# Retrieval keys by small instructions on PSUM, candidate sums in two batches, and 16 instead of 20 blocks of U with GpSimd's low parts

## The diff under test

The sums of candidates of heads 0 to 3 are made together after head 3 and those of heads 4 to 7 after head 7, each with ten instructions; the best pairs of a head follow three heads later, and four heads are left after the loop. For the prompt tokens the rows and columns of the pairs are no longer compared in instructions over 4096 elements in SBUF, but in 16 + 16 instructions over 256 elements, each with its first operand in PSUM; the sums over ranks now read with a stride. `UA` goes from 20 to 16 and `G0` from 3 to 4, so the stage with the groups of gates still starts at block 32. The sample tokens keep the old way.

```diff
--- before.py
+++ after.py
@@ -49,7 +49,7 @@
 UNSC = 1.0 / (SC * SC)
 
 
-UA = 20
+UA = 16
 SEGMENTS = [("glu", 16), ("wq0", 16), ("ua0", UA), ("ub0", NK - UA), ("v0", NK), ("win", 32), ("wout", 8),
             ("wq1", 16), ("ua1", UA), ("ub1", NK - UA), ("v1", NK)]
 FIRST, _n = {}, 0
@@ -1160,7 +1160,7 @@
         act3 = big[:, 0:TAIL].rearrange("p (j t) -> p j t", j=NK)
         GROUPS = TP // GT
         UBT = (NK - UA) // RING
-        G0 = 3
+        G0 = 4
         GA = UA + G0 * RING
         TRIPS, PER = 3, 4
         BODIES = GROUPS // PER
@@ -1373,10 +1373,6 @@
                 for s, v_, i_, r in lists:
                     cnt.add(vv.max_index(i_[:, 8:16], v_[:, 8:16], r))
                 cnt.wait()
-            def sums_of_head(h):
-                candidates(v, cnt, main, slice(h, 2 * PH, PH), 2)
-                cnt.wait()
-
             def pairs_of_head(h):
                 r = main
                 hs_ = [(r.cand[:, j * PH + h, :], r.rest2[j], r.sc[:, j * PH + h], r.posu[:, j * PH + h])
@@ -1400,19 +1396,24 @@
                 v.wait_ge(pss[L], b + 1)
                 best([(score[:, b, j * NK:(j + 1) * NK], main.val[:, f, j * PH + h], main.idu[:, f, j * PH + h],
                        main.rest[j]) for j in range(2)])
-                if f:
-                    sums_of_head(h)
-                    pairs_of_head(h)
+                if f and h in (PH // 2 - 1, PH - 1):
+                    candidates(v, cnt, main, (h + 1 - PH // 2, PH + h + 1 - PH // 2), PH // 2)
+                    cnt.wait()
+                if f and PH // 2 - 1 <= h < PH - 1:
+                    pairs_of_head(h - (PH // 2 - 1))
+            for h in range(PH // 2, PH):
+                pairs_of_head(h)
             return best
 
-        def candidates(v, cnt, r, which, nh):
+        def candidates(v, cnt, r, firsts, nh):
             at = 0
             for a0, na, nb in RECTS:
                 sh = [P, nh, na, nb]
-                cnt.add(nc.vector.tensor_tensor(
-                    r.cand[:, which, at:at + na * nb].rearrange("p h (a b) -> p h a b", a=na),
-                    r.val[:, 0, which, a0:a0 + na, None].to_broadcast(sh),
-                    r.val[:, 1, which, None, 0:nb].to_broadcast(sh), ALU.add))
+                for which in (slice(h, h + nh) for h in firsts):
+                    cnt.add(nc.vector.tensor_tensor(
+                        r.cand[:, which, at:at + na * nb].rearrange("p h (a b) -> p h a b", a=na),
+                        r.val[:, 0, which, a0:a0 + na, None].to_broadcast(sh),
+                        r.val[:, 1, which, None, 0:nb].to_broadcast(sh), ALU.add))
                 at += na * nb
 
         def peer_keys_dve(v, cnt, r):
@@ -1426,7 +1427,7 @@
             cnt.link(vv.tensor_copy(r.idh[:, :, :, 2:TK + 2], r.idu))
             cnt.add(vv.tensor_tensor(r.key_steps, r.idh[:, 0, :, 2:TK + 2], r.idh[:, 0, :, 1:TK + 1], ALU.subtract))
             if r is samp:
-                candidates(v, cnt, r, slice(0, nh), nh)
+                candidates(v, cnt, r, (0,), nh)
             cnt.wait()
 
         def peer_pairs_dve(v, cnt, r, L):
@@ -1479,7 +1480,35 @@
             cnt.link(past(threes, threes, RECT_AT[6]))
             cnt.add(plus(total, p_fives, RECTS[2][2]))
             cnt.link(past(p_threes, threes, RECT_AT[7]))
-            cnt.link(plus(r.row_start, p_threes, RECTS[3][2]))
+            cnt.add(plus(r.row_start, p_threes, RECTS[3][2]))
+            offsets = [0] + RECT_AT[:TK - 1]
+            for a in range(TK):
+                cnt.add(stt(out=by_rank(r, 1, a), in0=by_head(r, at), scalar=float(offsets[a]),
+                            in1=r.key_steps[:, :, a:a + 1].to_broadcast([P, r.nh, TK]), op0=ALU.is_ge, op1=ALU.mult))
+            cnt.wait()
+
+        def by_head(r, a):
+            return a.rearrange("p (h k) -> p h k", k=TK)
+
+        def by_rank(r, m, a):
+            return by_head(r, r.picked[m][:, a * r.n:(a + 1) * r.n])
+
+        def rank_sums(r, m):
+            return nc.vector.tensor_reduce(r.e12[:, m - 1], r.picked[m].rearrange("p (a n) -> p n a", a=TK), AX.X,
+                                           ALU.add)
+
+        def peer_second_main_dve(cnt, r):
+
+
+            at, column = ps[:, 0, 0:r.n], ps[:, 0, r.n:2 * r.n]
+            cnt.add(nc.vector.tensor_tensor(column, at, r.row_start, ALU.subtract))
+            cnt.link(rank_sums(r, 1))
+            for b in range(TK):
+                cnt.add(nc.vector.scalar_tensor_tensor(
+                    out=by_rank(r, 2, b), in0=by_head(r, column), scalar=float(b),
+                    in1=r.idh[:, 1, :, b + 2:b + 3].to_broadcast([P, r.nh, TK]), op0=ALU.is_equal, op1=ALU.mult))
+            cnt.wait()
+            cnt.link(rank_sums(r, 2))
 
         def peer_first_dve(v, cnt, r, L):
 
@@ -1489,13 +1518,10 @@
             pos = r.posu.rearrange("p h k -> p (h k)")
             if r is main:
                 peer_row_offset_dve(v, cnt, r, pos, L)
+                return
             L_(vv.tensor_copy(r.pos2, pos[:, :, None].to_broadcast([P, n, 2])))
             L_(vv.tensor_tensor(ranks2(r, ranks(r, r.past)), r.pos2[:, :, None, :].to_broadcast(pair),
                                 ranks2(r, starts[:, None, :].to_broadcast([P, n, TK])), ALU.is_ge))
-            if r is main:
-                L_(vv.tensor_tensor(heads(r, r.picked[1]), heads(r, r.past),
-                                    r.key_steps[:, :, None, :].to_broadcast(byhead), ALU.mult))
-                return
             cnt.add(vv.tensor_tensor(ranks(r, r.picked[0]), ranks(r, r.past), steps[:, None, :].to_broadcast([P, n, TK]),
                                      ALU.mult))
             L_(vv.tensor_tensor(heads(r, r.picked[1]), heads(r, r.past), r.key_steps[:, :, None, :].to_broadcast(byhead),
@@ -1506,6 +1532,9 @@
 
             vv = nc.vector
             L_ = cnt.link
+            if r is main:
+                peer_second_main_dve(cnt, r)
+                return
             n, pair, byhead = r.n, [P, r.n, TK // 2, 2], [P, r.nh, TK, TK]
             cnt.add(vv.tensor_tensor(r.col2, r.pos2, r.row_start[:, :, None].to_broadcast([P, n, 2]), ALU.subtract))
             L_(vv.tensor_reduce(r.e12[:, 0], ranks(r, r.picked[1]), AX.X, ALU.add))
@@ -2642,7 +2671,7 @@
                 peer_query_act(act, L)
                 peer_u_act(act, L, "ua", 0, 2)
                 peer_u_act(act, L, "ua", 2, 3, exp_at=0)
-                peer_u_act(act, L, "ua", 3, 5)
+                peer_u_act(act, L, "ua", 3, 4)
                 peer_u_act(act, L, "ub", 0, G0)
                 peer_ug_act(act, L)
                 peer_v_act(act, L)
```

## The computation

```python
q = (x @ w_q).reshape(T, 8, 256)
s1 = einsum('thd,nd->thn', q[..., :128], keys1)    # 128 keys in each half
s2 = einsum('thd,nd->thn', q[..., 128:], keys2)
v1, i1 = top_k(s1, 16); v2, i2 = top_k(s2, 16)
cand = v1[..., :, None] + v2[..., None, :]         # 16 x 16 sums
cidx = i1[..., :, None] * 128 + i2[..., None, :]
sc, pos = top_k(cand, 16)
idx = take_along_axis(cidx, pos); gate = softmax(sc)
act = gelu(einsum('tkd,td->tk', u_tab[idx], x)) * gate
out = einsum('tk,tkd->td', act, v_tab[idx])
```

## Where the time went without the edit

| | |
|---|---|
| median of 3 runs (lowest, highest) | 2006.03 us (2005.67, 2006.87) |
| the profiled execution | 2005.02 us, span 2003.3 us, mean granted clock of TensorE 0.953 |
| TensorE busy | 1854.5 us, 93% |
| VectorE busy | 1665.4 us, 83% |
| ScalarE busy | 1250.9 us, 62% |
| GpSimd busy | 422.6 us, 21% |

### Its profile

How to read it: one execution, slowest core, us unless ns; L and a number is a source line. 1 busy time by engine, 2 the same in 40 slices (tenths; PEclk the granted TensorE clock), 3 DMA queues, 4 the chain that set the end, 5 groups by cost and what they waited for, 6 DMA issues and landing times. The chain is left out here.

```text
span 2003.3 us, 48471 instructions
## 1 busy us (share of the span) xinstructions
PE 1854.5 (93%) x17692; PEld 1470.7 (73%) x17692; DVE 1665.4 (83%) x3319; ACT 1250.9 (62%) x2553; POOL 422.6 (21%) x375
## 2 busy tenths in 40 slices
PE   5468998999999999999999878989999999999998
PEld 4456777888888888888777756778888895444444
DVE  8975898788898788799777877987788987887997
ACT  8635886665655555555666657875656555666665
POOL 6311775000000122133100006760000001221330
PEclk9559999999999999999999679999999999999999
DMA  2105445555565888799755043456555567888995
GB/s 82 45 25 164 127 148 178 180 174 177 174 206 171 272 304 298 258 331 331 251 196 157 11 169 116 149 166 183 179 172 175 177 212 250 300 303 277 323 333 206
DMA packets 108057, 398.22 MB, mean 199 GB/s; under 512 B 12896, under 2 KB 13024, under 8 KB 107424
## 3 DMA queue, kind: packets, MB, share of 16 engines
q1 hardware_dynamic: 88992, 320.36, 47.8%
q0 software_dynamic: 18944, 76.33, 11.9%
HBM read 390.44 MB, written 6.19 MB: 198 GB/s over the span
## 5 line engine op out<-in xcount | busy, mean ns | idle before, releaser
L232 ACT ACTIVATE wsp<-ring 128x512 f16<-128x512 f32 x1200 | 750.5, 629 | 633.1 <-PE ps L295 482.5
L293 PE MATMUL ps<-hs,wsp 128*128 128x256 f16 (+1 forms) x2672 | 738.5, 276 | 29.2 <-POOL wsp L243 15.9
L295 PE MATMUL ps<-hs,wsp 128*128 128x256 f16 (+1 forms) x2672 | 738.3, 276 | 0.0
L294 PE MATMUL ps<-hs,wsp 128*128 128x256 f16 (+1 forms) x2672 | 738.2, 276 | 0.0
L245 DVE SCALAR_TENSOR_TENSOR wsp<-ring,wsp 128x512 f16<-128x512 f32 x624 | 417.4, 689 | 148.6 <-ACT wsp L232 147.3
L252 DVE SCALAR_TENSOR_TENSOR wsp<-ring,wsp 128x1024 f16<-128x1024 f32 x216 | 264.3, 1224 | 108.4 <-ACT wsp L232 104.3
L1861 PE MATMUL ps<-wsp,hT 128*128 128x512 f16 x1536 | 332.0, 379 | 0.0
L293 PEld LDWEIGHTS ps<-hs,wsp 128*128 128x128 f16 x2672 | 261.9, 98 | 74.8 <-POOL wsp L243 15.1
L295 PEld LDWEIGHTS ps<-hs,wsp 128*128 128x128 f16 x2672 | 262.0, 98 | 39.2
L294 PEld LDWEIGHTS ps<-hs,wsp 128*128 128x128 f16 x2672 | 262.0, 98 | 38.4
L293 PE MATMUL ps<-hT,wsp 128*128 128x256 f16 x1024 | 279.9, 273 | 3.2 <-DVE hT L1984 3.2
(11 more groups left out here) (367 smaller groups left out, 2135.3 us busy)
## 6 DMA issues: line engine op xcount, KB each, us to landing
ring<-in_v SPq DMA_DIRECT2D x256, 512.0 KB, 4.8
ring<-in_ub SPq DMA_DIRECT2D x216, 512.0 KB, 3.5
ring<-in_ua SPq DMA_DIRECT2D x40, 512.0 KB, 3.5
ring<-in_wq SPq DMA_DIRECT2D x32, 512.0 KB, 3.5
ring<-in_win SPq DMA_DIRECT2D x32, 512.0 KB, 3.5
ring<-in_glu SPq DMA_DIRECT2D x16, 512.0 KB, 4.2
big<-in_hgs POOLq DMA_DIRECT2D x1, 4096.0 KB, 13.2
ring<-in_wout SPq DMA_DIRECT2D x8, 512.0 KB, 3.7
```

The source lines that it names most:

```text
L232: nc.scalar.activation(wsp[:, k % 2, 0, cols], ring[:, k, cols], ACT.Copy, scale=scale).then_inc(hi_ready, 1)
L293: nc.tensor.matmul(out, w_hi, hi, start=start, stop=False, **kw)
L294: nc.tensor.matmul(out, w_hi, lo, start=False, stop=False, **kw)
L295: return nc.tensor.matmul(out, w_lo, hi, start=False, stop=stop, **kw)
```

## A guess before measuring

TensorE was taken as the bound: 1339.1 - 10.4 - 1326.2 = 2.5 us saved per layer, a little off for the clock, about 4 to 5 us for two layers. Forecast 2001.5 us, 8 times in 10 between 1994 and 2006.

## On the chip

Change in run time: +1.1%.

The changed kernel took 2028.7 us (median of 4 runs, 2025.4 to 2030.56) against 2006.45 us (2005.67 to 2007.79): a ratio of 1.0112, 95% interval 1.01 to 1.0125. It is slower by 22 us, outside the range that was foretold (1994 to 2006 us).

The account below looks back on a forecast made before the run.

Parts of the forecast that it names:

- TensorE's side: TensorE before its transposes, second layer: most of the 7.9 us of waits for GpSimd's low parts go, 16 blocks end near 1322.
- the small instructions: VectorE's way to the keys: 32 small instructions come, issuing every 0.34 us, 5.5 us per sixteen.
- two batches 5: Candidate sums on VectorE: about 14 us for eight heads before, about 5 us for the two batches.
- a last pair 5.4 us earlier: VectorE, second layer: the best pairs of the last head end about 5.4 us earlier, near 1296.
- The two reductions stay: VectorE's chain behind the last pair: the two sums over ranks remain, with no added time in the estimate.
- a chain 4.2 us shorter: VectorE from last pair to gates: wide products, copies and a subtraction go, small instructions come; about 4.2 us shorter.
- the clock: TensorE's clock after the new idle stretch of some 4 us: a little taken off the 2.5 us saved per layer.
- The other side: Gates ready only at 1332, TensorE idles 10 us before the moved blocks, each layer loses 3 us: 2012 us; slower 0.07.

## Afterwards

### Why the prediction was wrong

**The main cause.** Four blocks of U were moved from ahead of TensorE's transposes, which wait for VectorE's gates (the softmax over the chosen keys), to behind them, and the gates came no earlier. Times here are those of the second layer, in the frame of the kernel before: what a run's first scores came later is taken off, 14.4 us in the changed kernel. VectorE had the gates ready at 1336.7 us, 0.9 us later than before, while TensorE was through with its 16 blocks 14.8 us ahead of that and had nothing else in its order. It stood idle and then still had 16 blocks to do where it had had 12. With 20 blocks put back and all else of the change kept, the kernel took 2005.39 us, ratio 0.9993 (0.9984 to 1.0003) to the kernel before; with 16 blocks alone and the old retrieval it took 2021.12 us. So the move makes 14.5 of the 22 us with the old retrieval. The new retrieval, which costs nothing with 20 blocks, costs 7.6 us more beside 16: with the old one the gates came at 1333.8 us, 2.9 us earlier, which is 5.8 us for the two layers. The sum per layer closes: four blocks of 2.62 us are 10.5 us more behind the gates, TensorE begins its transposes about 2.3 us earlier than before (1336.8 against 1339.1), and the low clock costs an estimated 2.2 us, what is left of the 10.4 us measured. The trace bears this out: from the first transpose to the next matmul 1.33 us passed in place of 0.65, and the first fifteen matmuls behind it started 0.21 us apart in place of 0.11, 2.2 us together.

**Right: TensorE's side.** It was foretold that TensorE's waits for the low fp16 parts that GpSimd makes would mostly go and 16 blocks end near 1322 us. They fell from 7.9 to 2.1 us, and the blocks ended near 1322.0. With 20 blocks put back these waits were 2.1 us too, and with 16 blocks and the old retrieval 5.5, so most of the fall came from the new retrieval and not from there being fewer blocks.

**Right: the small instructions.** 5.5 us were foretold for sixteen of them with an operand in PSUM; 5.38 us were measured beside GpSimd and 5.39 without it. The prediction counted two copies that would go, and the trace before has one of them (1.18 us); its 4.2 us for the shorter chain comes out with one: 15.4 us go, 11.1 come.

**Wrong: "two batches 5", and with it a last pair 5.4 us earlier.** The prediction priced the two batches of ten candidate sums at 5 us together and so had the best pairs of all heads ready 5.4 us earlier. The two batches took 3.72 and 6.15 us, 9.9 together, and the pairs ended at 1301.5, just when they did before. The prediction saw that five sums took 0.74 us in one place and 2.84 beside GpSimd's subtractions, and then priced the batches as if fewer, larger visits would meet less of it. The 0.74 us that it called undisturbed stood in part beside GpSimd; in a real pause of GpSimd, at 1269.0 us, five sums took 0.54. Five of the ten instructions of the second batch were held up, for 1.15 to 1.22 us each: with the second operand copied to PSUM the batch fell from 6.15 to 1.18 us, no instruction of it took over 0.22, and the kernel took 2020.75 us. The other half of the sum, the wait for scores in the first heads, was foreseen, though at 3.6 us (14 - 5 - 5.4); it was 4.8 (7.6 us of such waits against 2.8), and so ate the 4.4 us that the batches saved (14.3 before, 9.9 after).

The Trainium skill bears on this in "SBUF — State Buffer", section "Who interferes with whom": a VectorE instruction with two inputs in SBUF contends with a GpSimd instruction that reads SBUF, one with at most one SBUF input outside the 2-port modes does not. The traces here agree: 6.15 against 1.18 us, and 0.34 us for each small instruction with its first operand in PSUM, with GpSimd busy or not.

**Wrong: "The two reductions stay", a chain 4.2 us shorter.** The prediction took the two sums over ranks to cost what they had cost, so that the chain from the last pair to the gates would shorten by 4.2 us. They stayed in number, but the new layout made them read 4096 fp16 values with a stride of 512 bytes, and they took 7.27 and 7.00 us in place of 4.40 and 4.42. The rest of the chain did shorten, by about 4.5 us, but these 5.4 us made it 0.9 us longer in all. With only the order of reading changed (the kernel then adds other products, so this tests the time alone), they took 4.41 and 4.42 us and the kernel 2016.27 us, so the stride alone is worth 12 us here. The diff showed the changed access pattern; the prediction read the count of elements and not their order.

The Trainium skill has the effect in "Vector Engine (DVE) Microarchitecture Reference", section "Measured stream behaviour on trn2": in a program on 32-bit words a column takes 1.73 ns in place of 1.054 when one source hops 4 KiB at every element. Here, with fp16 values and hops of 512 bytes, 7.00 us over 4096 elements is 1.71 ns, and 4.42 us is 1.08 ns, so the trace comes out close to it.

**Mis-sized: the clock.** The prediction took off "a little" for the clock after the idle stretch. After the 14.8 us stand the transposes and the larger part of the first late block ran at half the clock, some 2.2 us per layer. Even with 20 blocks, where the stand was only 4.5 us, the granted clock was 0.58 and 0.57 in two stretches of 2 us that began half a microsecond after the restart. That run would else have gained: its transposes began at 1337.0 us, 2.0 us ahead of the old start, and yet the last gelu of the 32 blocks came at 1371.9, just as before, and the first layer, from its first scores to its first product with gates, took 153.6 us against 153.5. Of the 2.0 us the clock took an estimated 1.7, worked out from 0.58 and 0.57 over 4 us; a wait of 0.35 us for VectorE's first low part took the rest.

**The other side was named, at about a quarter of its price.** The stated way to a slower kernel was that late gates leave TensorE idle 10 us before the moved blocks: 2012 us, 6 above the kernel before, where 22 were measured. The gates came at 1336.7 and not at 1332, TensorE stood 14.8 us, and the chance put on slower was 0.07.

Add the misses: 10.5 us per layer between the gates foretold (1326.2) and the gates measured (1336.7), of which 5.4 are the pairs and 5.1 the chain behind them, times two, and twice 2.2 us of clock are 25.4 us of the 27.2 between the 2001.5 us foretold and 2028.7.

### What to carry to other kernels

Before work is moved from ahead of a synchronisation to behind it, see which side comes last there: here four blocks that filled a wait cost nothing, and behind it each cost its full 2.6 us, with 2.2 us per layer of low clock after the stand. When a layout changes, price each reader of the new layout by its access pattern, not by its count of elements. Small VectorE instructions beside a busy GpSimd are priced by where their operands lie: with two in SBUF five of ten were held up for 1.15 to 1.22 us each, with one in PSUM none. Whether 16 blocks would pay with the reductions in order and the sums on PSUM together is open: no run had both.

### What the runs showed of the hardware that was not expected

- A reduction over 4096 fp16 elements took 7.0 to 7.4 us with a stride of 512 bytes and 4.4 us in order. GpSimd was idle during the second one, so it was not what made it long.
- The ten sums of four heads took 6.15 us beside GpSimd and 1.18 us with one operand in PSUM.
- After an idle stretch of 4.5 us the granted clock was still 1.00 in the first half microsecond of work and then 0.58 and 0.57 in two stretches of 2 us.
- The stage ahead of the change, whose code is the same, ended at different times: the first scores of layer 0 came at 211.9 us in the profile of the kernel before, at 215.9 after, and at 212.4, 213.1, 217.7 and 213.2 in the four experiments. Single spans differ by as much, so the layers were compared from their first scores on.
